# Loading the modulation weights and the first six row blocks ahead of the FFN1 weights, in a fused decoder layer

**Trace summary.** The page is one execution under the profiler, slowest core; times in us unless marked ns, Lnnn a source line. Parts: engine busy times, 40 slices in busy tenths (PEclk is TensorE's granted clock), DMA queues, the critical chain, the costliest instruction groups (busy, mean ns, idle before and its releaser), DMA issues.

```text
span 2298.7 us, 40126 instructions; the slowest of 8 cores (2281.2 to 2298.7 us)
## 1 busy us (share of the span) xinstructions
PE 2223.0 (97%) x13432; PEld 1238.6 (54%) x13432; DVE 1380.3 (60%) x2935; ACT 755.4 (33%) x1554; POOL 369.4 (16%) x312
## 2 busy tenths in 40 slices
PE   2999999999999999999999999999999999999998
PEld 1554555555555556644555555555555555555556
DVE  5664454555554642378676676767575758576544
ACT  2522222322222232244343434343433433333221
POOL 0002320210110210022202030303030303030210
PEclk9999999999999999999999999999999999999999
DMA  9974999888447522142938384746464646573756
GB/s 303 324 251 140 190 174 199 174 172 200 143 131 210 184 83 79 32 162 87 290 133 258 141 243 156 236 163 229 161 228 154 238 144 246 135 250 127 255 187 244
DMA packets 175912, 428.50 MB, mean 186 GB/s; under 512 B 80096, under 2 KB 102368, under 8 KB 154208
## 3 DMA queue, kind: packets, MB, share of 16 engines
q1 hardware_dynamic: 140720, 410.04, 56.0%
q0 software_dynamic: 33696, 14.62, 5.8%
q10 hardware_dynamic: 1296, 1.29, 0.2%
HBM read 385.33 MB, written 56.10 MB: 192 GB/s over the span
## 4 chain that ended last, share of the span: by engine, by line
PE 85%; DMA 8%; SPq 3%; DVE 2%; issue 2%; POOL 1%; ACT 0%; DVEq 0%; ACTq 0%; POOLq 0%
PE ps L1713 25%; PE ps L527 23%; PE ps L1748 13%; PE ps L689 10%; PE ps L1371 3%; PE ps L1347 2%; PE ps L1511 2%; PE ps L1508 2%; DMA t_arena<-ffn_w_gu 2%; DMA t_arena<-w_ada_t 1%; PE ps L664 1%; DMA t_arena<-scr_x 1%; SPq L414 1%; DMA scr_x<-t_arena 1%; PE ps L1449 1%
## 5 line engine op out<-in xcount | busy, mean ns | idle before, releaser
L527 PE MATMUL ps<-t_arena 128*128 128x384 bf16 x3872 | 640.7, 328 | 29.3 <-ACT t_arena L384 19.4
L1713 PE MATMUL ps<-t_arena 128*128 128x384 bf16 (+1 forms) x3872 | 618.4, 321 | 4.5 <-DVE t_arena L1670 3.3
L527 PEld LDWEIGHTS ps<-t_arena 128*128 128x128 bf16 x3872 | 379.1, 98 | 287.2 <-issue 40.8
L1713 PEld LDWEIGHTS ps<-t_arena 128*128 128x128 bf16 x3872 | 376.1, 98 | 241.4 <-issue 13.3
L334 POOL TENSOR_TENSOR t_stt<-t_stt,t_mhalf 128x1 f32<-128x1 f32 x193 | 121.6, 631 | 1603.1 <-DVE t_stt L323 1581.5
L342 ACT ACTIVATE t_arena<-t_arena,t_stt 128x1024 bf16<-128x1024 f32 (+1 forms) x193 | 238.4, 1239 | 313.6 <-DVE t_stt L326 297.0
L1748 PE MATMUL ps<-t_arena 128*128 128x512 bf16 x1408 | 322.9, 379 | 0.6 <-DMA t_arena<-scr_d 0.6
L689 PE MATMUL ps<-t_arena 128*128 128x512 bf16 x1320 | 291.9, 381 | 0.9 <-DVE t_arena L608 0.9
L545 DVE TENSOR_TENSOR t_arena<-ps,t_sg 128x384 bf16<-128x384 f32 x242 | 134.3, 556 | 250.8 <-PE ps L527 244.7
L621 POOL TENSOR_TENSOR t_arena<-t_arena 128x1024 f32<-128x1024 f32 x95 | 229.2, 2414 | 275.0 <-DVE t_arena L615 275.0
L317 DVE BATCH_NORM_STATS2 t_stt<-t_arena 128x6 f32<-128x512 f32 x386 | 253.6, 678 | 25.8 <-DMA t_arena<-scr_x 15.7
(11 more groups left out here) (96 smaller groups left out, 1406.0 us busy)
## 6 DMA issues: line engine op xcount, KB each, us to landing
t_arena<-scr_gu SPq DMA_DIRECT2D x121, 1024.0 KB, 8.4
t_arena<-scr_d SPq DMA_DIRECT2D x44, 1024.0 KB, 5.4
t_arena<-w_ada_t SPq DMA_DIRECT2D x72, 512.0 KB, 10.0
t_arena<-x_c SPq DMA_DIRECT2D x66, 512.0 KB, 6.8
t_arena<-scr_x SPq DMA_DIRECT2D x65, 512.0 KB, 8.4
t_arena<-ffn_w_gu SPq DMA_DIRECT2D x44, 512.0 KB, 15.2
t_arena<-ffn_w_down SPq DMA_DIRECT2D x44, 512.0 KB, 6.4
scr_x<-t_arena SPq DMA_DIRECT2D x33, 512.0 KB, 3.3
```

The source lines that it names most:

```text
L527: ins = pe.matmul(bk.f[:, 0:384], lhsT=w[:, kc, which, s2 * 128:(s2 + 1) * 128], rhs=hT.ap[:, kc, 0:384], start=(kc == 0), stop=(kc == 7))
L1713: ins = pe.matmul(bk.f[:, 0:T], lhsT=wv[:, kc, gu, s2 * 128:(s2 + 1) * 128], rhs=hTs[0].ap[:, kc, 0:T], start=(kc == 0), stop=(kc == 7))
```

**Old kernel.**

- times of three runs, us: 2294.69, 2530.14, 2736.17
- profiled execution: its own time, us: 2300.23
- profiled execution: span of the slowest core, us: 2298.7
- granted TensorE clock, mean of each core: 0.997 to 0.999
- PE busy: 2223.0 us, 97%
- DVE, ACT, POOL busy: 60%, 33%, 16%
- chain of work that ended last: PE 85%, DMA 8%, SP's queue 3%, DVE 2%

**Computes.**

```python
mod = (silu(c) @ w_ada + b_ada).reshape(b, 9, 1024)         # sh1, sc1, g1, sh2, ...
h = ln(x) * (1 + sc1) + sh1                                  # D_MODEL 1024
y = (silu(h @ ffn1_w_gate) * (h @ ffn1_w_up)) @ ffn1_w_down  # D_FF 2816
x = layer_norm(ALPHA * x + 0.5 * g1 * y)
# then sliding-window attention beside multi-scale pooling, then FFN2 the same way
```

**Change tried.** The 16 modulation loads go out without weight pieces among them, the rows of tile 1 go out ahead of the last four of them, and all FFN1 groups follow. For group 0, tile 0's products are walked by piece (`gate_and_up_wide`): four PSUM banks are open together, and each piece is used for all four products when it is cast. Besides, planning lags are changed (casts on DVE, the first eight dots, the folds of FFN2's down weights, the mixer's layer norms), the planned pace of the GpSimd cast DMAs goes from 90e3 to 60e3 bytes per us, and the mixer's exponentials are planned only after FFN1's last sigmoid.

```diff
--- before.py
+++ after.py
@@ -553,12 +553,12 @@
             yield from p_gateup1(t, fc, 0, hT, bg, w)
             bu = yield from FB.take()
             yield from p_gateup1(t, fc, 1, hT, bu, w)
-
-            def evac():
-                sg = yield from SG.take()
-                spawn(0, a_silu1(t, fc, bg, sg))
-                spawn(0, v_gated(t, fc, bu, sg, aT, freed))
-            spawn(0, evac())
+            spawn(0, evac1(t, fc, bg, bu, aT, freed))
+
+        def evac1(t, fc, bg, bu, aT, freed):
+            sg = yield from SG.take()
+            spawn(0, a_silu1(t, fc, bg, sg))
+            spawn(0, v_gated(t, fc, bu, sg, aT, freed))
 
         pre_res = {}
 
@@ -574,8 +574,36 @@
             yield from s_fetch(x, rows(x_c, gb), ("r1", gb))
             pre_res[gb] = x
 
-        def gateup1(tiles, lag):
-            for step in range(NFC + lag):
+        def gate_and_up_wide(t, j, hT, aT, freed):
+
+            bks = []
+            for _ in range(4):
+                bks.append((yield from FB.take()))
+            for q in range(4):
+                while not h_ready(("t1", t)) or (j, q) not in WK:
+                    yield None
+                yield PE, *h_conds(("t1", t)), (WK[j, q], (j, q)), *[f for bk in bks for f in bk.freed]
+                for f in [f for bk in bks for f in bk.freed]:
+                    PE.wait_ge(*f)
+                PE.wait_ge(WK[j, q], (j, q))
+                for kc in (2 * q, 2 * q + 1):
+                    PE.wait_ge(HK[("t1", t), kc], (("t1", t), kc))
+                    for n in range(4):
+                        s2, which = n // 2, n % 2
+                        ins = pe.matmul(bks[n].f[:, 0:384], lhsT=wgu[j][:, kc, which, s2 * 128:(s2 + 1) * 128], rhs=hT.ap[:, kc, 0:384],
+                                        start=(kc == 0), stop=(kc == 7))
+                        if kc == 7:
+                            ins.then_inc(p_ffn.sem, p_ffn.up(("gu", t, 2 * j + s2, which), (5 + n) * mm_n(384)))
+                if q < 3:
+                    PE.t = PE.now + 8 * mm_n(384)
+            for s2 in range(2):
+                spawn(0, evac1(t, 2 * j + s2, bks[2 * s2], bks[2 * s2 + 1], aT, freed))
+
+        def gateup1(tiles, lag, wide=0):
+            for j in range(wide):
+                t, hT, aT, freed = tiles[0]
+                yield from gate_and_up_wide(t, j, hT, aT, freed)
+            for step in range(2 * wide, NFC + lag):
                 for q, (t, hT, aT, freed) in enumerate(tiles):
                     fc = step - lag * q
                     if 0 <= fc < NFC:
@@ -732,16 +760,14 @@
                 yield from s_fetch(x, rows(x_c, i), ("n1", i))
                 PRE[i] = x
             for i in range(16):
+                if i == 12:
+                    for k in range(3):
+                        x = yield from XR.take()
+                        yield from s_fetch(x, rows(x_c, 3 + k), ("n1", 3 + k))
+                        PRE[3 + k] = x
                 yield (SP,)
                 sp.dma_start(out=ada0[i].ap, in_=w_adat[i // 8][i % 8]).then_inc(ada0[i].land.sem, ada0[i].land.up(("ada", i), SP, 524288))
-                if i in (8, 10, 12, 14):
-                    yield from s_gu_piece(0, (i - 8) // 2)
-            for j in range(1, NGRP):
-                if j == 2:
-                    for i in range(3):
-                        x = yield from XR.take()
-                        yield from s_fetch(x, rows(x_c, 3 + i), ("n1", 3 + i))
-                        PRE[3 + i] = x
+            for j in range(NGRP):
                 for q in range(4):
                     yield from s_gu_piece(j, q)
                 if j == 4:
@@ -779,7 +805,7 @@
             gst.give(st, (a_cast, (j, q)))
 
         def v_cast1(st, j, q):
-            yield DVE, (st.land, (j, q), 1.0 if j < 3 else 3.0), *clear_of(j)
+            yield DVE, (st.land, (j, q), 1.0 if j < 2 else 5.0), *clear_of(j)
             for f in clear_of(j):
                 DVE.wait_ge(*f)
             DVE.wait_ge(st.land, (j, q))
@@ -816,7 +842,7 @@
             for sec in range(2):
                 for j in range(8):
                     t, k = ada0[sec * 8 + j], ("ada", sec * 8 + j)
-                    yield DVE, (t.land, k), (a_fold, "csr0")
+                    yield DVE, (t.land, k, 2.0 if sec == 0 else 0.0), (a_fold, "csr0")
                     DVE.wait_ge(v_set, "msc")
                     DVE.wait_ge(a_fold, "csr0")
                     DVE.wait_ge(t.land, k)
@@ -1125,7 +1151,7 @@
             for k in range(ln, NFC, 3):
                 yield from until((fs.land, ("w2", k)), *([(fo.land, ("s2", prev))] if prev is not None else []))
                 free = [(fo.land, ("s2", prev))] if prev is not None else [(fout.land, ("wo", 7)), (p_fold, ("wo", 7, 1)), (v_dot, (8, 7))]
-                yield DVE, (fs.land, ("w2", k), 9.0), (a_fold, ("row", 8, 1)), *free
+                yield DVE, (fs.land, ("w2", k), 7.0), (a_fold, ("row", 8, 1)), *free
                 for f in free:
                     DVE.wait_ge(*f)
                 DVE.wait_ge(a_fold, ("row", 8, 1))
@@ -1149,7 +1175,7 @@
                 else:
                     dst, src, nb = scr_gu[i - 5].rearrange("p k g n -> k p (g n)"), wgu_d[1][i - 5], 1 << 21
                 pool.dma_start(out=dst, in_=src).then_inc(casts[i].sem, casts[i].up(0, POOL, nb))
-                t0 += nb / 90e3
+                t0 += nb / 60e3
 
         n2_own = [Slot(view(A1 + i * 2048, [1024])) for i in range(3)]
 
@@ -1163,7 +1189,7 @@
             yield from ready(0)
             a1_free = [(v_dot, (1, 7))]
             spawn(3, second())
-            yield from gateup1([(0, hTs[0], aTs[0], a1_free)], 0)
+            yield from gateup1([(0, hTs[0], aTs[0], a1_free)], 0, 1)
             yield from until((p_ffn, ("gu", 1, NFC - 1, 1)))
             spawn(2, pre_ffn1(2, hTs[0]))
             XS.free[0].freed = list(hTs[1].freed)
@@ -1315,7 +1341,7 @@
                     yield None
                 yield from s_pre2(gb)
                 x = PRE["n2", gb]
-                layer_stats(2, keys[i], x.ap, (x.land, keys[i]), LN_EPS)
+                layer_stats(2, keys[i], x.ap, (x.land, keys[i]), LN_EPS, 9.0 if t > 0 else 3.0)
                 while not n2s:
                     yield None
                 spawn(2, a_normal(keys[i], n2s[i].ap, x.ap, n2s[i].freed))
@@ -1619,7 +1645,7 @@
             MB[gb, "E"] = E
             nm, Z, es_, rv = (MB[gb, "sm"].ap[:, i, :] for i in range(4))
             for half in range(2):
-                yield from until((v_mix, ("nm", gb, half)))
+                yield from until((v_mix, ("nm", gb, half)), (a_silu, (10, NFC - 1)))
                 bks = MB[gb, half]
                 yield ACT, (v_mix, ("nm", gb, half)), *E.freed
                 for f in E.freed:
```

**Predicted.** TensorE was taken to bound the kernel nearly everywhere, waiting at the start. A full engine from 46.7 us instead of 56.1 gains 9.4 us, the mixer nothing: from the undisturbed 2294.69 to 2286 us, within 2274 to 2299.

**Effect.** The edit cost 0.67% of the run time.

| | before | after |
|---|---|---|
| median, us | 2297.2 | 2311.49 |
| ratio, with 95% interval | | 1.0067 [1.0048, 1.0087] |
| profiled execution: its own time, us | 2300.23 | 2309.72 |
| profiled execution: span of the slowest core, us | 2298.7 | 2308.1 |

The account below looks back on a forecast made before the run.

Parts of the forecast that it names:

- The mixer's later statistics and exponentials act off PE, which waits little there, and are worth nothing.: Mixer: its later-planned statistics and exponentials don't run on PE, which waits little there; given nothing in the sum.
- PE is full from the equivalent of 46.7 us, 9.4 us gained.: Start: with 32 products (5.3 us) done at 52 us, equal to a full engine from 46.7 us; 9.4 us gained.
- where 1.6 was forecast: Start: weights leaving the way to the last dot, less rows entering it, bring the dots forward by some 1.6 us.
- tile 1 was taken as modulated by 52 us: Start: group 0 is used piece by piece until about 52 us, by when tile 1 should be modulated too.
- the rate of the prediction: FFN products once both tiles run: 8.29 us for 50, or 0.166 us each.
- its 56.1: Start before the change: 96 products done by 72.03 us are 15.9 us of work, a full engine from 56.1 us.
- The gain isn't lost at the down products.: First down products, at 177.38 us: 9 us earlier they still run behind the folds until the end, 28.65 us later.
- The other side: Start: in-order SP waits for tile 0's normalised rows, last four modulation loads come late, PE waits for pieces: about 2303 us.

**Why the prediction was wrong.**

The measured outcome was +0.67%, 2311.49 us after 2297.2, where 2286 us had been forecast. The main cause is the later planning of the mixer rows' statistics (a lag of 9 us, or 3 for the first rows, on their modelled landing): put into the kernel before by itself, that lag gave 2308.87 us, ratio 1.0037 [1.0005, 1.0069], and lengthened FFN2 from 1179.7 to 1186.7 us; with the lag and the hold on the exponentials taken out of the kernel after, FFN2 was back at 1180.6 us and the time at 2300.64. The mean of the eight cores' spans (median over the executions), which varies less than the slowest core, was 2288.0 us before, 2298.2 after, and 2298.9 with the lag alone. Point by point:

- *The mixer's later statistics and exponentials act off PE, which waits little there, and are worth nothing.* This step failed, and it is the largest miss. It took the small idle time of PE (3.3 us a core in FFN2) as a sign that a reordering off PE costs nothing. But the lag moves a whole static plan: PE's and DVE's order in FFN2 changed throughout, and PE's idle time there rose to 11.4 us a core. Nearly all of the rise, 7.8 us, is waiting for DVE's gated product. Five times on every core, DVE's product of a row with the norm's gamma now starts inside GpSimd's addition of beta and takes 3.19 us for 1.22; a gated product stands behind it, and PE waits 1.28 us for its PSUM bank. With that addition cut to a quarter of its columns, order unchanged, these stalls vanished and 4.3 of FFN2's 9.3 us came back in the profile, but only 1.4 us in the time (2310.08 us), while PE's waits behind DVE's swish grew from 3.3 to 6.5 us a core. So that the new order costs the time is shown; how much of it is the clash with GpSimd isn't. DVE's waits for fetched rows are no second cause by their length, 19.3 us a core before and 19.8 after; they moved from the rows' statistics to the residual additions, behind which PE's banks wait, and that this matters is read from the trace: no run took them away. The held exponentials cost nothing: without the hold the kernel took 2314.26 us.
- *PE is full from the equivalent of 46.7 us, 9.4 us gained.* The mechanism was right, the size was off. The dots did come earlier (2.6 us on average, where 1.6 was forecast), and the first FFN product on average by 1.5 us (47.3 against 48.8). But tile 1 was taken as modulated by 52 us. On core 7 its statistics ran between and behind the last dots, its normalisation followed the casts on ACT, and its modulation began at 54.64; PE was full from 57.15, with 37 products done. At 0.166 us each, the rate of the prediction, that is a full engine from 51.0 us on, a gain of 5.1 over its 56.1; the same sum over all cores gives 52.1 after 56.5, a gain of 4.4. The stage to tile 1's down products shows 4.9, and less over more profiles: 201.1 to 202.8 us in four kernels with the new start, 205.6 to 206.0 in three with the old one. (A fifth with the new start, the one without lag and hold, is left out here: two of its cores came some 25 us late.) With the start alone the kernel took 2296.44 us, ratio 0.998 [0.9949, 1.0012], and the mean of the cores' spans fell from 2288.0 to 2286.4.
- *The gain isn't lost at the down products.* Right: core 7's first ones came 7 us earlier, and tile 1's still 4.9 us earlier on average over the cores of the two profiles.
- *The pace of the cast DMAs (60e3 for 90e3 bytes per us) and the fold's lag (7 for 9 us)* had no term in the sum. In FFN1's middle, kernels with both took 643.2 us on average and kernels without 638.9, about 4 us. Alone they gave 2302.56 us, ratio 1.0028 [0.9993, 1.0063], and the mean of the cores' spans rose from 2287.7 to 2292.1 us, with no execution of one kernel inside the range of the other. So they are a second cost of about 4 us, which took away what the start gained. Which of the two it is stays open.
- *The other side: SP waits for tile 0's rows and the queue runs dry.* It didn't come: SP's three fetches of tile 1's rows took 5.63 us from 14.56 us on, and the DMA engines were fully busy from 20 to 40 us.

The parts add up. In the medians of the time: 2297.2 us before, 2296.44 with the start alone, 2300.64 with the pace and fold's lag on top, 2311.49 with the mixer edits too. By stage, as means over the profiles with and without each edit: the start gives 3.6 us, the pace and the fold's lag cost 4.3 in FFN1's middle, the mixer's lag 1.8 at the mixer's start (238.3 against 236.5) and 8.8 in FFN2 (1188.5 against 1179.7, without the kernel with the shorter addition), together a loss of 11.3 us, where the mean of the cores' spans rose by 10.2. The slowest core lost some 4 us more, and that stays open, as does why one core of each pair takes longer in an execution.

The Trainium skill, page "SBUF — State Buffer", section "SBUF: two separate sides", says that VectorE and GpSimd share one pair of ports as an exclusive lock that a VectorE operation with two SBUF inputs needs too, and that the loser blocks for the whole instruction. The trace agrees: GpSimd's addition ends at 1446.78, the product that started inside it at 1447.86, 1.08 us later and close to a whole product's 1.22.

**What to carry to other kernels.**

In a kernel whose order is planned ahead, a lag that looks harmless reorders everything behind it: compare the engines' instruction orders stage by stage, and time each edit of a bundle by itself. PE at 97% busy isn't proof of slack on DVE, for an in-order DVE that stalls 2 us longer holds PSUM banks and so PE. A gain at the start is counted only from the moment at which the second tile, too, has been normalised and modulated. And one profile of each kernel isn't enough to price a stage: FFN1's middle took 641.0 to 645.3 us in five kernels that differ little or not at all there.

**What the runs showed of the hardware.**

Two elementwise operations on SBUF didn't slow each other gradually on DVE and GpSimd: the gamma product of 128x1024 float32 took 1.22 us alone, 3.19 us when it began just inside a 2.35 us addition on GpSimd, and 1.57 us beside one of 0.73 us, each time ending about 1.1 us after the addition had. A stall of PE can cost more than itself: after the 3.21 us wait on core 0 the granted clock was 0.84 over the next 10.97 us (the lower level, 1.2 GHz, for part of it), and 63 products took 12.08 us, 0.192 each, against 0.166 in the stretch before the wait; that is 1.6 us on top. The five stalls of 1.28 us on core 7 had no such sequel: its granted clock was 1.00 throughout FFN2. The cores of one execution differ though they run the same program: one core of each pair (0 and 1, 2 and 3, and so on) was 4.4 to 21.2 us longer than the other in every one of 100 executions, before the change as after.
